# Three high-part buffers instead of four after attention, and a fetched item in the fourth one's memory

**Profile.** One profiled execution on the slowest core, in us unless ns is written; L12 is line 12 of the kernel. 1 busy time (PEld: TensorE's weight loads), 2 busy tenths in 40 slices (PEclk: granted clock), 3 DMA queues, 4 the chain that ended last, 5 costly groups with the idle time before them and its releaser, 6 DMA issues.

```text
span 426.9 us, 4839 instructions; the slowest of 8 cores (419.8 to 426.9 us)
## 1 busy us (share of the span) xinstructions
PE 398.2 (93%) x1882; PEld 275.4 (65%) x1882; DVE 223.3 (52%) x268; ACT 215.5 (50%) x276; POOL 47.8 (11%) x41
## 2 busy tenths in 40 slices
PE   4997999999999989999999999989999899999673
PEld 4784877888888875878888888764543444444122
DVE  1869527865537354799988987786200300000004
ACT  3855416776647564997778766783120331122001
POOL 2067000131111100000000000035240000000000
PEclk8897899999999989999999999999999999999998
DMA  8999955992232195999999999999999999999970
GB/s 174 354 329 340 330 179 190 293 319 84 100 98 100 66 362 180 284 300 317 295 272 325 337 341 336 336 324 340 332 336 335 334 340 332 339 334 325 333 227 25
DMA packets 19513, 116.31 MB, mean 272 GB/s; under 512 B 2578, under 2 KB 2979, under 8 KB 6436
## 3 DMA queue, kind: packets, MB, share of 16 engines
q1 hardware_dynamic: 18752, 114.89, 81.9%
q10 hardware_dynamic: 740, 1.12, 0.9%
HBM read 115.75 MB, written 0.26 MB: 272 GB/s over the span
## 4 chain that ended last, share of the span: by engine, by line
PE 73%; DVE 9%; DMA 7%; ACT 5%; SPq 3%; issue 2%; ACTq 1%; DVEq 0%
PE bank L1181 14%; PE bank L1183 13%; PE bank L1182 13%; PE bank L1483 13%; DMA raw<-w_out 5%; PE bank L1494 4%; PE bank L1504 4%; DVE wl L838 3%; PE bank L1315 3%; DMA raw<-w_v 2%; SPq L435 2%; ACT wh L559 2%; PE bank L1376 2%; PE bank L1308 1%; PE bank L1560 1%
## 5 line engine op out<-in xcount | busy, mean ns | idle before, releaser
L838 DVE TENSOR_TENSOR wl<-raw,wh 128x2048 fp32r<-128x2048 f32 x24 | 58.7, 2447 | 17.8 <-ACT wh L559 17.6
L559 ACT ACTIVATE wh<-raw 128x2048 fp32r<-128x2048 f32 x24 | 46.0, 1915 | 15.9 <-PE bank L1183 11.4
L1483 PE MATMUL bank<-raw,h_own 128*64 128x512 f32 x192 | 45.1, 601 | 1.2 <-DVE h_own L864 1.2
L838 DVE TENSOR_TENSOR wl<-raw,high 128x2048 fp32r<-128x2048 f32 x15 | 34.2, 2288 | 4.4 <-ACT high L559 4.4
L559 ACT ACTIVATE high<-raw 128x2048 fp32r<-128x2048 f32 x15 | 28.7, 1919 | 4.3 <-PE bank L1183 4.3
L1120 DVE TENSOR_TENSOR xT<-xT,bank 128x256 f32<-128x256 f32 x4 | 1.7, 421 | 55.3 <-PE bank L1560 55.3
L1181 PE MATMUL bank<-wl,hT 128*128 128x512 f32 x68 | 27.7, 407 | 2.0 <-DVE wl L838 2.0
L1134 DVE TENSOR_TENSOR aT<-bank,sg 128x128 f32<-128x128 f32 x11 | 3.2, 292 | 46.7 <-ACT sg L800 46.7
L1181 PE MATMUL bank<-xl,wh 128*128 128x512 f32 x64 | 26.4, 412 | 0.0
L1483 PEld LDWEIGHTS bank<-raw,h_own 128*64 128x64 f32 x192 | 12.4, 136 | 21.7 <-issue 19.5
L1183 PE MATMUL bank<-wh,hT 128*128 128x512 f32 x64 | 25.3, 396 | 0.0
(11 more groups left out here) (255 smaller groups left out, 838.3 us busy)
## 6 DMA issues: line engine op xcount, KB each, us to landing
raw<-w_in SPq DMA_DIRECT2D x30, 1024.0 KB, 17.8
raw<-w_out SPq DMA_DIRECT2D x15, 1024.0 KB, 9.4
raw<-w_su SPq DMA_DIRECT2D x7, 1024.0 KB, 13.2
raw_high<-w_in SPq DMA_DIRECT2D x6, 1024.0 KB, 10.1
raw<-w_q SPq DMA_DIRECT2D x4, 1024.0 KB, 23.2
raw<-w_k SPq DMA_DIRECT2D x4, 1024.0 KB, 29.6
raw<-w_ao SPq DMA_DIRECT2D x4, 1024.0 KB, 8.1
raw<-w_sv SPq DMA_DIRECT2D x4, 1024.0 KB, 11.0
```

The costliest lines, as they stand in the source:

```text
L559: nc.scalar.activation(hi_of(n), raw_of(n), ACT.Copy).then_inc(w_hi, 1)
L838: nc.vector.tensor_tensor(lo_of(n), raw_of(n), hi_of(n).bitcast(F32), ALU.subtract).then_inc(w_lo, 1)
L1483: ins = nc.tensor.matmul(bank[b][side(kk % 2), :], h_own[:, kk, :], piece(raw_of(n), k), start=kk < 2, stop=kk >= KD - 2)
```

**Starting point.**

| | before |
|---|---|
| median of 3 runs | 430.67 us (429.77 to 430.87) |
| profiled execution | 429.41 us, span of its slowest core 426.9 us |
| TensorE busy | 398.2 us (93%) |
| VectorE busy | 223.3 us (52%) |
| ScalarE busy | 215.5 us (50%) |
| DMA | 116.31 MB, mean 272 GB/s |

**Computes.**

```python
def swiglu_ffn(h, w_in, w_out):
    g, u = jnp.split(h @ w_in, 2, axis=-1)
    return (jax.nn.silu(g) * u) @ w_out

for i in range(DEPTH):            # DEPTH = 2
    h = rms_norm(x, mixer_norm_w[i])
    if i % N_MIXERS == 0:
        x = x + forgetting_attention(h, attn_w_in[j], attn_b_f[j], attn_w_out[j])
    else:                         # gelu(h @ w_in) = u, v; v normalised and mixed over 128 tokens
        x = x + spatial_gating_mixer(h, sgu_w_in[j], ...)
    x = x + swiglu_ffn(rms_norm(x, ffn_norm_w[i]), ffn_w_in[i], ffn_w_out[i])
return rms_norm(x, final_norm_w)
```

**Patch.** After attention the high parts use three buffers, so each split of an item stands one item later in the programs of ScalarE and VectorE (`hi(n + 4)` becomes `hi(n + 3)`, `lo` likewise). Item 19's split, which stood ahead of the first Silu, goes behind it. The memory of the fourth buffer, `high3`, lies where the mixer later has `mix`. It takes a fetched item (`mixed`) from the end of attention (`pv_done` is H when the last head is weighed) until item 57.

```diff
-    HI_SLOT[_n] = _n % 2 if FIRST["k"] <= _n < FIRST["ao"] else _n % HI_SLOTS
...
-HI_AFTER[FIRST["ao"] + 6] = HI_AFTER[FIRST["ao"] + 7] = FIRST["ao"] - 1
+LATE_SLOTS = 3
...
+    return n % (HI_SLOTS if n < FIRST["k"] else LATE_SLOTS)
...
+HI_SLOT = {n: high_slot(n) for n in range(WHOLE) if n not in PLAIN}
+HI_AFTER = {n: max([m for m in HI_SLOT if m < n and HI_SLOT[m] == HI_SLOT[n]], default=-1) for n in HI_SLOT}
+HI_AFTER[FIRST["ao"] + 5] = FIRST["ao"] - 1
...
-        "hidden0": (FIRST["sv"] - 1, N_ITEMS)}
+        "mixed": (FIRST["ao"] - 0.5, FIRST["su"]), "hidden0": (FIRST["sv"] - 1, N_ITEMS)}
...
-        high.append(at("high3", [P, ITEM], F32R, top[0])[:, :])
+        room_at["mixed"] = top[0]
...
+                elif SLOT[n] == "mixed":
+
+                    sp.wait_ge(pv_done, H)
...
             features_high(0, N_FF0)
             tokens_squared(0)
-            hi(19)
...
-                    hi(n + 4)
+                    hi(n + 3)
                     hidden_high(j - 1)
...
                 if j == 0:
-                    hi(n + 4)
-                hi(n + 5)
+                    hi(n + 3)
+                hi(n + 4)
             for i in range(CHUNKS - 1):
-                hi(FIRST["out0"] + i + 4)
+                hi(FIRST["out0"] + i + 3)
...
             tokens_squared(1)
-            hi(FIRST["sv"] + 3)
+            hi(FIRST["sv"] + 2)
...
                 n = FIRST["sv"] + 2 * b
-                hi(n + 4)
+                hi(n + 3)
...
                 if b < 3:
-                    hi(n + 5)
+                    hi(n + 4)
...
             scale_from(2, 1, r_col[:, 0:1])
-            lo(19)
```

More of the change, by code:

```diff
@@ L111, in lo_count, with high_slot @@
     return sum(1 for m in range(n + 1) if m not in PIECED and m not in PLAIN) + len(before)
-HI_SLOT, HI_AFTER = {}, {}
-for _n in range(WHOLE):
-    HI_SLOT[_n] = _n % 2 if FIRST["k"] <= _n < FIRST["ao"] else _n % HI_SLOTS
-    HI_AFTER[_n] = max([m for m in HI_SLOT if m < _n and m not in PLAIN and HI_SLOT[m] == HI_SLOT[_n]], default=-1)
-HI_AFTER[FIRST["ao"] + 6] = HI_AFTER[FIRST["ao"] + 7] = FIRST["ao"] - 1
+LATE_SLOTS = 3
+def high_slot(n):
+    if FIRST["k"] <= n < FIRST["ao"]:
+        return n % 2
+    return n % (HI_SLOTS if n < FIRST["k"] else LATE_SLOTS)
+HI_SLOT = {n: high_slot(n) for n in range(WHOLE) if n not in PLAIN}
+HI_AFTER = {n: max([m for m in HI_SLOT if m < n and HI_SLOT[m] == HI_SLOT[n]], default=-1) for n in HI_SLOT}
+HI_AFTER[FIRST["ao"] + 5] = FIRST["ao"] - 1
 ROOM = {"high2": (6, N_ITEMS), "high3": (FIRST["k"] - 1, N_ITEMS), "own": (FIRST["k"] - 1, N_ITEMS),
         "queries": (9.5, N_ITEMS), "inputs0": (FIRST["ao"] - 1, 23), "inputs1": (FIRST["ao"] - 1, 31),
-        "hidden0": (FIRST["sv"] - 1, N_ITEMS)}
+        "mixed": (FIRST["ao"] - 0.5, FIRST["su"]), "hidden0": (FIRST["sv"] - 1, N_ITEMS)}
 LOADS = [*range(23), 24, 25, 26, 23, *range(27, N_ITEMS)]
@@ L1047, in _ @@
                 if j >= 1:
-                    lo(n + 4)
+                    lo(n + 3)
                     hidden_low(j - 1)
@@ L1056, in _ @@
                 if j == 0:
-                    lo(n + 4)
-                lo(n + 5)
+                    lo(n + 3)
+                lo(n + 4)
             for i in range(CHUNKS - 2):
-                lo(FIRST["out0"] + i + 4)
+                lo(FIRST["out0"] + i + 3)
                 if i == 0:
@@ L1066, in _ @@
             features(1, N_SGU)
-            lo(FIRST["sv"] + 2)
+            lo(FIRST["sv"] + 1)
             dve.wait_ge(x1_sq, 2)
             mean_of(1, ss[:, 1:2])
-            lo(FIRST["sv"] + 3)
+            lo(FIRST["sv"] + 2)
             scale_from(3, 1, r_col[:, 1:2])
```

**Forecast.** From about 180 us fetching was taken to bound the kernel. Gain 0 to 3.15 us, mostly 0.5, and loss 0 unless lateness passes 6.9 us gave 430.2 us, no change; range 427.0 to 432.8 us.

**Outcome.** Run time went up by 1.1%.

| | before | changed |
|---|---|---|
| median of 4 runs | 430.77 us (429.77 to 432.23) | 435.87 us (434.95 to 446.24) |
| ratio | | 1.0107, 95% interval 1.0077 to 1.0136 |
| profiled execution | 429.41 us, span 426.9 us | 434.95 us, span 432.6 us |
| DMA, mean over the span | 272 GB/s | 269 GB/s |

The change makes the kernel about 4.6 us slower (430.77 x 0.0107).

A forecast was written before the change was run, and what follows sets the result against it.

The forecast's parts named there:

- TensorE two times late, 5 to 6 us in all: At the first Silu and the gated mixer's start: TensorE is 5 to 6 us late, which later waits absorb.
- Item 19 behind the first Silu, about 2.8 us: At the first Silu: item 19 can't be split ahead, so TensorE starts it about 2.8 us late.
- The same at the mixer's start: At the gated mixer's start: one split of 1.9 + 2.3 us again stands behind a Gelu.
- In the steady stretch three buffers are enough: In the steady stretch: splits still fit, 1.9 + 2.3 us after a buffer comes free, against two items' 5.6 us.
- Waits of 6.9 us near the end absorb the lateness: Second feed-forward's output: TensorE's 5.0 + 1.9 = 6.9 us of waits for fetched items absorb 5 to 6 us of lateness.
- The early item is worth 0 to 3.15 us, mostly 0.5: After attention, from about 158 us: one item fetched early into the freed memory gains 0 to 3.15 us, mostly 0.5.
- The way to slower that was named: Two late starts, with the mixer's longer chain, exceed 6.9 us on the slowest core: 432.5 us; chance of slower 0.29.

**Why the prediction was wrong.**

The prediction was 430.2 us and no change; the kernel took 435.87 us, by the ratio 1.07% or 4.6 us more. The main cause: with three buffers TensorE starts late at three places (the end of attention, the first Silu, the first Gelu), 10.8 us in all on the mean of the cores, and the waits for fetched items near the end absorb 6.4 us of it. What is over, 4.4 us, is the loss. The waits themselves are 2.7, 2.9 and 3.0 us, 8.6 of the 10.8; the rest is time at a lower clock. That the first two late starts carry most of the loss was shown on one other chip: the changed kernel took 453.33 us, with these two put right and all else kept 445.48 us, and the kernel before 442.54 us. That the third costs time was read from the traces; the edit that was to put it right moved it ahead of the Gelu instead (446.71 us).

- **TensorE two times late, 5 to 6 us in all.** The prediction had counted a late start at the first Silu and one at the first Gelu. This is the step that failed, as a third late start was missed, 2.7 us at the end of attention, and the lateness was 10.8 us. After attention, item 16 shares a high buffer with item 13 instead of 12, and on ScalarE its high part stands ahead of the copy of the attention output on which TensorE depends. The trace of the changed kernel on core 5 shows it (ScalarE's and TensorE's lines of the timeline: start us, us, engine, what, idle before it in brackets):

```profile
158.18 0.60 PE L1332 MATMUL bank<-ident,o_tok 128*128 128x128 f32 x4
...
160.21 1.91 ACT L570 ACTIVATE wh<-raw 128x2048 fp32r<-128x2048 f32 x1 [4.51 <-PE bank L1192]
162.03 0.58 ACT L664 ACTIVATE o_plain<-bank 128x512 f32<-128x512 f32 x1
...
162.66 7.13 PE L1385 MATMUL bank<-raw,o_plain 128*128 128x512 f32 x16 [2.48 <-ACT o_plain L664]
```

  ScalarE sat idle for 4.51 us until item 13 was used, and only then made the high part and the copy; TensorE waited 2.48 us. The kernel before makes this high part earlier, and its ScalarE then stands ready for the copy (core 5, same order):

```profile
157.62 1.90 ACT L559 ACTIVATE wh<-raw 128x2048 fp32r<-128x2048 f32 x1
162.41 0.60 ACT L653 ACTIVATE o_plain<-bank 128x512 f32<-128x512 f32 x1 [2.89 <-PE bank L1323]
```

  Moving this one wait in the kernel before, and nothing else, brought the same 2.5 us stall and about 3 us more time (445.91 against 442.54 us, on a chip with a lower clock). The Trainium skill, page "Perfetto Trace Analysis", section on the tensor engine instruction, says that ScalarE's queue is strictly first in, first out; these rows agree, as the transposes for the copy (the first line) were done at about 158.8 us and the copy still stood behind the high part until 162.03.

- **What TensorE's clock does behind a wait.** The prediction put no price on it. After the 3.2 us wait for item 19's low part, three of the eight cores ran for a while at half the clock, and their stretch from the first to the last Silu was 64.5 us instead of 61.7. Windows of core 3 in the changed kernel:

```profile
core 3: us, PE busy (x) PEld busy (x) DVE busy (x) ACT busy (x) POOL busy (x), PEclk, DMA share, GB/s
180.00:184.00 4.00, 3.07 (x14) 2.15 (x12) 0.52 (x2) 3.63 (x4) 0.00 (x0) 1.00 0.80 305
184.00:188.00 4.00, 1.69 (x4) 1.41 (x5) 4.00 (x2) 3.53 (x2) 0.00 (x0) 0.70 1.00 352
188.00:192.00 4.00, 4.00 (x12) 3.03 (x11) 2.66 (x2) 0.00 (x0) 0.00 (x0) 0.50 0.25 78
192.00:196.00 4.00, 4.00 (x19) 3.28 (x18) 2.00 (x3) 3.39 (x4) 0.00 (x0) 0.95 0.75 262
```

  The granted clock is 0.50 (1.2 GHz) after the idle time, with 12 products in 4 us instead of 19. The Trainium skill, page "TensorE: Matmul & The Clock Gate", section "What's actually happening", says that the throttled clock is the state of rest and that activity lifts it; the rows agree.

  Three other cores took 24.8 us instead of 20.0 at the end of attention, from the last scores to the turning of tokens. Only 1.6 of these 4.8 us lie behind the new stall. In both kernels TensorE first waits 1.42 us for the last exponential, and after that wait too the clock fell on some cores. In the kernel before this happened on three of eight, whose stretch was 18.9, 18.9 and 20.5 us instead of 17.3, and in the changed kernel on four. Windows of core 4 in the changed kernel, whose new stall begins at 168.5 us:

```profile
core 4: us, PE busy (x), PEclk, DMA share, GB/s
158.00:160.00 2.00, 0.58 (x6) 1.00 1.03 414
...
162.00:164.00 2.00, 2.00 (x8) 0.50 0.06 25
...
172.00:174.00 2.00, 2.00 (x4) 0.50 1.02 356
```

  and of core 7 in the kernel before, which has no such stall, with the same columns:

```profile
160.00:162.00 2.00, 2.00 (x11) 0.50 1.01 418
```

  On the mean of the cores the clock makes 2.2 us of the 10.8: 1.6 behind the two stalls, and 0.6 ahead of them, where the change has no part. As the time is that of the slowest core, 2.8 and 4.8 us on some cores count for more than their mean: the slowest core of the profiled execution is one of those with 24.8 us.

- **Item 19 behind the first Silu, about 2.8 us.** This held: from the first to the last Silu 58.8 us became 61.7 us on the cores whose clock stayed. With the split put back ahead of the Silu, and only that, TensorE's wait for this low part (3.2 us) was gone, and on a chip where the kernel before took 439.12 us the kernel took 442.99 us (three buffers without the early item: 448.3 us).

- **The same at the mixer's start.** This held too: 15.9 us became 18.9 us from the first Gelu to the last. Part of the chain, in both kernels, is the Gelu's table load, 1.28 us in the trace, at which the Trainium skill, page "ScalarE: Activation LUTs", section "What ACT_TABLE_LOAD costs", also puts it (1283 ns).

- **In the steady stretch three buffers are enough.** This held. The Silu stretch is longer by 2.9 us on the undisturbed cores, which the start explains (a wait of 3.2 us in place of 0.3), and from the last Silu to the turning of tokens it is 31.8 us in both kernels.

- **Waits of 6.9 us near the end absorb the lateness.** The size was about right on the mean (6.4 us of the last stretch, the second feed-forward's output, were given back) but what had to be absorbed was 10.8 us. The 6.9 us had been read on core 2, where this stretch was longest, 30.0 us; on cores 6 and 7 it was 25.0 us, and the least that it takes without a wait is 20.1. In the changed kernel the waits for output weights are nearly gone, 5.0 + 1.9 us on core 2 before against 0.4 us there after, and TensorE bounds the end:

```profile
PE bank L1503 <- DMA raw<-w_out: 0.4, 1, 0.4
```

- **The early item is worth 0 to 3.15 us, mostly 0.5.** No gain can be seen. Without it, three buffers took 448.3 us on a chip where the kernel before took 439.12 us, so it isn't what costs. What it is worth alone stays open: the changed kernel and the one without the item were not run on one chip. Where TensorE bounds the end, as in all variants traced here, an earlier fetch should have nothing to shorten; this is argued, not shown.

- **The way to slower that was named.** The prediction's rival was that the late starts exceed the waits, at 432.5 us. This is what happened, but it was given a chance of 0.29 and sized 3.4 us too low: its two late starts, 5.9 us as measured, are less than the 6.4 us that the waits gave back on the mean of the cores, and the missed stall and the clock took the sum past them.

**What to carry to other kernels.**

When buffers of a ring are taken away, look beyond the steady stretch at each border between stages: list for every split which item now frees its buffer, and what stands behind it in the same engine's program. A wait that moves by one item costs nothing by itself, until an instruction on the critical path stands behind it. Lateness of an engine is absorbed only once, by the waits it still has further on, and each core has its own (4.9 to 9.9 us here). So add up all late starts, with the clock that a stall costs, before setting them against that sum.

**What the runs showed of the hardware.**

- Waits of TensorE of 1.4 to 3.2 us were followed by half the clock on some cores and not on others, in one execution of one program: the stretch behind attention took 20.0, 21.6 or 24.8 us in the changed kernel and 17.3, 18.9 or 20.5 us in the kernel before. With the copy ahead of the high part, and so with the wait of 1.4 us alone, it took 17.7 us on two cores, 19.3 on one and 20.9 or 21.0 on five, on a chip with a lower clock on the whole.
- The chips differed by more than the change: the kernel before took 430.77, 439.12 and 442.54 us on three of them. On the slowest, in a stretch without idle time, a core was granted 0.81 of the clock (188 to 192 us, with both late starts put right), where the first chip gave 1.00 in the kernel before. Window of core 2 there, with the columns of core 3 above:

```profile
188.00:192.00 4.00, 4.00 (x18) 3.31 (x17) 3.58 (x2) 1.92 (x1) 0.00 (x0) 0.81 0.97 311
```

  The Trainium skill, page "TensorE: Matmul & The Clock Gate", section "Seeing it yourself", names a peak-current limiter that takes a die to 13/16 of the clock under dense matmuls. This row agrees with 13/16 (0.8125), but the first chip ran the same dense products on eight cores at 1.00, so the limit isn't met on every chip.
- The same change costs 1.07% on the first chip and 2.44% on the slowest (2.0% on its cores 0 to 3). On the two slower chips TensorE waited for no fetched item near the end in any traced variant, so there nothing was left to absorb a stall. That the kernel before has fewer such waits there, as TensorE is later at a lower clock, is likely but not shown, as its trace was taken on the first chip alone.
